# The first rows of a two-block transformer kernel are normalised by diagonal products, and TensorE is given 56 products of ones during the loads

## The edit

The normalised rows are no longer written before they are turned. VectorE writes three diagonals instead (the identity times each row's inverse root) and TensorE multiplies the unnormalised rows by them, as products and not as transposes. The bias lines follow behind these jobs, and while both are open the splits go no further than piece `in1_cq0`. 32 products of the block of ones, whose result nothing reads, run once the block is set, 12 more after the second tile of rows has landed, and 12 more after the square sums. The constants called `held` (408 KB) and the parameters called `final` (512 KB) are loaded by ScalarE's queue after the lines are stored, no longer at the start; VectorE waits for `held` before its next work behind the turned rows.

```diff
@@ TensorE @@
-            pe.wait_ge(sem("const_in"), 64)
+            def warm(count):
+
+                for _n in range(count):
+                    mm(psum[:, 7, 0:P], ones[:, :], ones[:, :], start=True, stop=True)
+
+            pe.wait_ge(sem("ones"), 1)
+            warm(32)
+            pe.wait_ge(sem("x1_in"), 16)
+            warm(12)
+            pe.wait_ge(sem("sq1"), 3)
+            warm(12)
+            taken[0] = 1
+            limit[0] = "in1_cq0"
+            pe.wait_ge(sem("norm1"), 3)
+            for k in range(KD):
+                ps = opened(f"h1_{k}")
+                cols = slice(P * k, P * k + P)
+                mm(ps[:, 0:META], one["Xm"][0:META, cols], turner_meta, start=True, stop=True)
+                for t in range(TT):
+                    last = mm(ps[:, META + P * t:META + P * t + P], X[:, t, cols], turners[:, t, :], start=True, stop=True)
+                closed(last, f"h1_{k}")
+                arrivals[k] = f"h1_{k}"
+            pe.wait_ge(sem("onehot_in"), 16)
             pe.wait_ge(sem("relneg"), 1)
             for v in range(2):
                 ps = opened(f"line{v}")
                 oh = cst("onehot").rearrange("p (v n) -> p v n", v=2)
                 a = PARAM["rel"][0]
                 closed(mm(ps[0:BH, 0:LINE], pbuf[0:33, a:a + BH], oh[0:33, v, :], start=True, stop=True), f"line{v}")
-            taken[0] = 1
-            pe.wait_ge(sem("norm1"), 2)
-            pe.wait_ge(sem("norm1_act"), 1)
-            Xn = one["Xn"].rearrange("p (t n) -> p t n", t=TT)
-            transposes_of(Xn, lambda k: f"h1_{k}", meta=one["Xnm"])
+            limit[0] = None
@@ ScalarE @@
             act.dma_start(cbuf[:, :], consts[:, 0:NCHELD]).then_inc(sem("const_in"), 16)
-            act.dma_start(att1["held"], consts[:, NCHELD:NEARLY]).then_inc(sem("const_in"), 16)
-            act.dma_start(att1["S"][:, 0:NLATE - NEARLY], consts[:, NEARLY:NLATE]).then_inc(sem("const_in"), 16)
             act.dma_start(pbuf[:, :], params[:, 0:NHELD]).then_inc(sem("const_in"), 16)
-            act.dma_start(att1["final"], params[:, NHELD:NPARAM]).then_inc(sem("final_in"), 16)
+            act.dma_start(att1["S"][:, 0:NLATE - NEARLY], consts[:, NEARLY:NLATE]).then_inc(sem("onehot_in"), 16)
...
             first_parts(1)
-            second_tile("1", jn)
+            turned_out(lambda k: f"h1_{k}", hT, ALL, lambda k: par("attn_norm")[:, k:k + 1])
             act.wait_ge(sem("meta_zero"), 2)
...
             act.dma_start(line_dram, att1["PTm"][0:BH, 0:2 * LINE]).then_inc(sem("lines_out"), 16)
-            turned_out(lambda k: f"h1_{k}", hT, ALL, lambda k: par("attn_norm")[:, k:k + 1])
+            act.dma_start(att1["held"], consts[:, NCHELD:NEARLY]).then_inc(sem("held_in"), 16)
+            act.dma_start(att1["final"], params[:, NHELD:NPARAM]).then_inc(sem("final_in"), 16)
             act.wait_ge(sem("lamsum"), 2)
@@ VectorE @@
+            dve.wait_ge(sem("const_in"), 32)
+            a = PARAM["rel"][0]
+            signal(V_.memset(pbuf[32:33, a:a + BH], NEG), "relneg")
             dve.wait_ge(sem("sq1"), 3)
             inv_rms(st[:, 4:7], st[:, 0:3], D, st[:, 24:27], st[:, 27:30], "rms1")
-            dve.wait_ge(sem("const_in"), 64)
-            a = PARAM["rel"][0]
-            signal(V_.memset(pbuf[32:33, a:a + BH], NEG), "relneg")
-            Xn = one["Xn"].rearrange("p (t n) -> p t n", t=TT)
-            signal(V_.tensor_scalar(Xn[:, 0, :], X[:, 0, :], st[:, 4:5], None, ALU.mult), "norm1")
-            signal(V_.tensor_scalar(one["Xnm"][0:META, :], one["Xm"][0:META, :], st[0:META, 6:7], None, ALU.mult), "norm1")
+            signal(V_.tensor_scalar(turner_meta, ident[0:META, 0:META], st[0:META, 6:7], None, ALU.mult), "norm1")
+            for t in range(TT):
+                signal(V_.tensor_scalar(turners[:, t, :], ident, st[:, 4 + t:5 + t], None, ALU.mult), "norm1")
...
             turned_rest(lambda k: f"h1_{k}", hT, ALL, lambda k: par("attn_norm")[:, k:k + 1])
+            dve.wait_ge(sem("held_in"), 16)
             dve.wait_ge(sem("lamexp"), 1)
```

More of the change, by code:

```diff
@@ L251, in build @@
         turners = scr[:, 0:TT * P].rearrange("p (t n) -> p t n", t=TT)
+        turner_meta = scr[0:META, TT * P:TT * P + META]
         relu2 = arena[:, 0:2048].rearrange("p (s n) -> p s n", s=4)
@@ L538, in need, with transposes_of @@
                     freed(pe, arrivals.pop(k))
-            def transposes_of(src, name_of, meta=None, turn_of=lambda k: ident, ks=range(KD)):
+            def transposes_of(src, name_of, ks=range(KD)):
                 for k in ks:
@@ L544, in transposes_of @@
                     ps = opened(name)
[L545 to L548, removed]
                     for t in range(TT):
-                        last = nc.tensor.transpose(ps[:, at + P * t:at + P * t + P], src[:, t, P * k:P * k + P], turn_of(k))
+                        last = nc.tensor.transpose(ps[:, P * t:P * t + P], src[:, t, P * k:P * k + P], ident)
                     closed(last, name)
@@ L828, in _ @@
             out1_part(2, 1, lambda: first_rows(0))
[L830 to L833, removed]
             tok = slice(0, SEQ)
@@ L1326, in half_sums @@
                         signal(square_sums(X[:, t, s_], 2 * nh + t, junk[:, t, s_]), tag)
-            def second_tile(which, dst):
-                act.wait_ge(sem("rms" + which), 1)
-                signal(A(dst[:, 1, :], X[:, 1, :], ACT.Copy, scale=st[:, 5:6]), "norm" + which + "_act")
             def exponentials(g):
@@ L1951, in _ @@
             signal(V_.memset(st[:, 2:3], 1.0), "meta_column")
+            dve.wait_ge(sem("const_in"), 32)
+            a = PARAM["rel"][0]
+            signal(V_.memset(pbuf[32:33, a:a + BH], NEG), "relneg")
             dve.wait_ge(sem("sq1"), 3)
             inv_rms(st[:, 4:7], st[:, 0:3], D, st[:, 24:27], st[:, 27:30], "rms1")
-            dve.wait_ge(sem("const_in"), 64)
-            a = PARAM["rel"][0]
-            signal(V_.memset(pbuf[32:33, a:a + BH], NEG), "relneg")
-            Xn = one["Xn"].rearrange("p (t n) -> p t n", t=TT)
-            signal(V_.tensor_scalar(Xn[:, 0, :], X[:, 0, :], st[:, 4:5], None, ALU.mult), "norm1")
-            signal(V_.tensor_scalar(one["Xnm"][0:META, :], one["Xm"][0:META, :], st[0:META, 6:7], None, ALU.mult), "norm1")
+            signal(V_.tensor_scalar(turner_meta, ident[0:META, 0:META], st[0:META, 6:7], None, ALU.mult), "norm1")
+            for t in range(TT):
+                signal(V_.tensor_scalar(turners[:, t, :], ident, st[:, 4 + t:5 + t], None, ALU.mult), "norm1")
             lam = par("lam").rearrange("p (r n) -> p r n", r=4)
             for n in range(2):
-                ins = V_.tensor_tensor_reduce(out=scr[:, 32 * n:32 * n + DQK], in0=lam[:, 2 * n, :], in1=lam[:, 2 * n + 1, :],
+                ins = V_.tensor_tensor_reduce(out=scr[:, 384 + 32 * n:384 + 32 * n + DQK], in0=lam[:, 2 * n, :], in1=lam[:, 2 * n + 1, :],
                                               scale=1.0, scalar=0.0, op0=ALU.mult, op1=ALU.add,
```

## What the kernel has to compute

```python
def rms_norm(x, g, eps=1e-6):
    xf = x.astype(jnp.float32)
    y = xf * lax.rsqrt(jnp.mean(xf * xf, axis=-1, keepdims=True) + eps)
    return (y * g.astype(jnp.float32)).astype(x.dtype)
...
hn = rms_norm(h, attn_norm[l])
proj = hn @ w_in[l]
...
bias = bias_tab[t5_bucket(q_pos[:, None], pos[None, :])]   # added to attention scores
lam = jnp.exp(jnp.sum(lp[0] * lp[1])) - jnp.exp(jnp.sum(lp[2] * lp[3])) + lam_init
```

## The kernel as it stood

| what | value |
|---|---|
| median of 3 runs (lowest, highest) | 961.72 us (958.26, 963.18) |
| profiled execution, its time / its span | 960.17 / 958.4 us |
| mean granted TensorE clock of the span | 0.994 |
| TensorE matmuls busy | 917.6 us (96%) |
| VectorE busy / ScalarE busy | 629.6 us (66%) / 464.7 us (48%) |
| TensorE busy in the first 20 us | 6.74 us |
| TensorE busy from 30 to 40 us | 10.00 us |

### Profiler output for the unedited kernel

The page is one execution under the profiler, slowest core; times in us unless marked ns, Lnnn a source line. Parts: engine busy times, 40 slices in busy tenths (PEclk is TensorE's granted clock), DMA queues, the critical chain, the costliest instruction groups (busy, mean ns, idle before and its releaser), DMA issues. The chain is left out here.

```text
span 958.4 us, 17499 instructions
## 1 busy us (share of the span) xinstructions
PE 917.6 (96%) x6858; PEld 819.3 (85%) x6858; DVE 629.6 (66%) x1339; ACT 464.7 (48%) x924; POOL 156.5 (16%) x111
## 2 busy tenths in 40 slices
PE   4999989999999999989999999999999999999998
PEld 1987678999999989879988898998888889999996
DVE  4567666665557587797997977545956665445543
ACT  5553564554445455374334674354454464454451
POOL 2000000000000007000975315000000023233221
PEclk9999999999999999999999999999999999999999
DMA  8540233475565544546542202022555546555551
GB/s 304 174 138 23 88 111 132 133 233 163 177 220 164 188 161 158 176 131 221 172 136 68 67 5 76 2 70 89 168 184 184 189 152 215 184 176 176 190 184 44
DMA packets 38678, 139.61 MB, mean 146 GB/s; under 512 B 4330, under 2 KB 4586, under 8 KB 38596
## 3 DMA queue, kind: packets, MB, share of 16 engines
q1 hardware_dynamic: 37184, 134.17, 42.6%
q10 hardware_dynamic: 884, 2.49, 0.8%
q0 software_dynamic: 528, 1.84, 0.6%
HBM read 137.39 MB, written 1.08 MB: 144 GB/s over the span
## 5 line engine op out<-in xcount | busy, mean ns | idle before, releaser
L1804 DVE TENSOR_TENSOR parts<-raw,parts 128x1024 fp32r<-128x1024 f32 (+2 forms) x225 | 286.7, 1310 | 143.0 <-ACT parts L1297 139.2
L1297 ACT ACTIVATE parts<-raw 128x1024 fp32r<-128x1024 f32 (+2 forms) x225 | 228.3, 1049 | 125.1 <-PE psum L531 95.9
L529 PE MATMUL psum<-hT,parts 128*128 128x256 f32 (+1 forms) x928 | 265.4, 286 | 3.4 <-DVE hT L1821 2.0
L530 PE MATMUL psum<-hT,parts 128*128 128x256 f32 (+1 forms) x928 | 264.0, 284 | 0.0
L531 PE MATMUL psum<-hT,parts 128*128 128x256 f32 (+1 forms) x928 | 262.3, 283 | 0.0
L529 PEld LDWEIGHTS psum<-hT,parts 128*128 128x128 f32 x928 | 176.3, 190 | 6.9 <-DVE hT L1821 2.9
L531 PEld LDWEIGHTS psum<-hT,parts 128*128 128x128 f32 x928 | 177.5, 191 | 0.0
L530 PEld LDWEIGHTS psum<-hT,parts 128*128 128x128 f32 x928 | 176.7, 190 | 0.6
L529 PE MATMUL psum<-parts,arena_r 128*128 128x512 f32 x344 | 135.1, 393 | 3.7 <-issue 3.0
L531 PE MATMUL psum<-parts,arena_r 128*128 128x512 f32 x344 | 134.0, 389 | 0.0
L530 PE MATMUL psum<-parts,arena_r 128*128 128x512 f32 x344 | 133.9, 389 | 0.0
(11 more groups left out here) (324 smaller groups left out, 1183.7 us busy)
## 6 DMA issues: line engine op xcount, KB each, us to landing
raw<-weights SPq DMA_DIRECT2D x247, 512.0 KB, 4.2
raw<-weights SPq DMA_DIRECT2D x4, 384.0 KB, 7.1
X<-x SPq DMA_DIRECT2D x2, 512.0 KB, 6.2
out<-X SPq DMA_DIRECT2D x2, 512.0 KB, 2.6
arena<-lines POOLq DMA_DIRECT2D x1, 768.0 KB, 9.5
cbuf<-consts ACTq DMA_DIRECT2D x1, 561.0 KB, 5.2
arena<-lines POOLq DMA_DIRECT2D x1, 544.0 KB, 7.3
arena<-params ACTq DMA_DIRECT2D x1, 512.0 KB, 8.7
```

The lines of the kernel that those rows point to most:

```text
L529: mm(ps, a, c, start=start, stop=False)
L530: mm(ps, a, d, start=False, stop=False)
L1297: signal(A(split_slot(name)[0], whole_piece, ACT.Copy), "first_parts")
L1804: signal(V_.tensor_tensor(second, whole_piece, first.bitcast(F32), ALU.subtract), "split_vector")
```

## Expected

A chain binds the first 30 us. Ones to 16 us, groups 3.7, lines 1.4, first piece to 23.9; constants until 26, then 0.75 and 1.16: second piece at 28.0, 1 us earlier. Forecast 960.8 us, 957.5 to 963.8.

## Timing with the edit

New time over old: 1.0056, so slower.

| | before | after |
|---|---|---|
| median (lowest, highest), 11 runs each | 960.64 us (958.26, 963.18) | 966.75 us (962.42, 967.91) |
| ratio after / before, 95% interval | | 1.0056 [1.0041, 1.0070] |
| profiled execution, its time / its span | 960.17 / 958.4 us | 965.80 / 964.0 us |
| mean granted TensorE clock of the span | 0.994 | 0.989 |
| TensorE matmuls busy | 917.6 us (96%) | 933.9 us (97%) |

The change makes the kernel 0.56% slower, about 5.4 us; the two medians differ by 6.1 us. The eleven times of the changed kernel lie in two groups: four from 962.4 to 964.5 us with a mean granted clock of 0.992 to 0.995, and seven from 965.8 to 967.9 us with 0.989 to 0.991; the profiled execution is one of the seven, so the slow stretches that it shows need not stand in the four. TensorE's busy time rises by 16.3 us, of which the products of ones alone are 14.17.

The account below looks back on a forecast made before the run.

Parts of the forecast that it names:

- the sum: First 30 us: the predicted times added up to the second weight piece's start, 28.0 us, 1 us earlier than before.
- The clock's fall: TensorE idle 4 us before the second piece, then slow 4 to 5 us: costs some 2 us, about 963.0; no separate chance.
- So what counts is when the second piece starts: TensorE is nearly always busy beyond its first piece, so the second piece's start, 29.0 us before, sets the time.
- There the gain stops: After the first piece: VectorE waits for held constants, issued near 22 us, 4 us to load; second piece starts at 28.0.
- The 56 end near 16 us: TensorE's start: products of ones at 0.44 us each, 0.22 at full pace, full pace 5.6 us after the first.
- The eight groups of 272 columns then take 3.7 us: TensorE after the ones: turning the rows by diagonal products takes 3.7 us, ahead of the bias lines' 1.4.
- The first piece runs at 0.124 us: TensorE's first weight piece, after the bias lines: products issued every 0.124 us, from 20.9 to 23.9 us.
- The strongest way to the other side: The same rival as The clock's fall: about 963.0 us; no separate chance, slower by over 0.5% had 0.05.

## Looking back

### Why the prediction was wrong

The prediction said 960.8 us, at most 963.8, most likely no change; the kernel takes 966.75 us, 0.56% more than before. Its base was 961.72 us, the median of three executions; over eleven that median is 960.64.

The main cause is the limit that the change puts on splitting ahead: while the turned rows and the bias lines are open, ScalarE and VectorE may split one weight piece, no longer five. TensorE then reaches its second piece before VectorE has split it, waits 2.69 us, and in the profiled execution its clock falls behind the wait. The prediction had this limit as the source of its gain. With the limit alone taken away the kernel took 960.62 us, as before the change (1.0000, interval 0.9991 to 1.0009), although the constants were as late as in the changed kernel. With the constants alone loaded early again and the limit kept, it took 964.37 us (1.0035, interval 1.0021 to 1.0050). So the limit costs time with the constants late and, as far as the comparison with the kernel before shows, with them early too. That the late constants cost 2.4 us where it stands is not clear of noise, and a kernel with neither was not run.

The step that failed in the sum is the price of the turned rows, 3.7 us where 7.7 were measured: behind the limit, all of it delays the second piece. The clock's fall, which the prediction kept as a rival, and a slow stretch near 55 us that it did not have, came on top. Step by step:

- "So what counts is when the second piece starts": too short a path. With the constants loaded early the second piece started at 28.81 us, 0.3 us earlier than before the change, and the kernel was still 0.35% slower. The limit delays the splits of four pieces, so their buffers come free late: the load of the seventh piece was issued at 28.3 us there, and at 19.6 before the change. TensorE met that delay as a wait of 2.71 us ahead of the first value product (1.05 before). The sum had nothing for this.
- "There the gain stops", the wait of VectorE for the 408 KB of constants as what sets the start of the second piece: right. They landed 3.7 us after their issue, where 4 was estimated.
- "The 56 end near 16 us": right; they ended at 15.1 us in this execution and at 16.3 in two others. They also do what was assumed: the lines took 1.43 us instead of 2.74 (13.27 to 16.01 us), and without the ones the kernel took 970.68 us.
- "The eight groups of 272 columns then take 3.7 us": wrong, and this term moved the sum. They took 7.7 us at full clock, longer than the transposes they replace (some 6.7 us, at the slow pace). For the 128-row products the price was right: with the eight 16-row products moved ahead of them, the sixteen took 0.47 us per pair, about what the sum gave a whole group. What was left out is the 16-row product ahead of each pair. Alternating cost 2.0 us over the eight groups, and the 16-row products took 0.235 us each even in a row. Each product leaves two records in the trace, and each record, of 16 columns or of 128, took some 0.118 us there, so a price per column fits only the large ones. The Trainium skill, TensorEngine Tiling (Array Packing), section Key Properties, says that changing the tiling mode drains TensorE, and gives no time for it; whether the 2.0 us are such a drain no run shows. The constants were therefore issued at 25.5 us and not near 22, and the second piece started at 31.70 and not at 28.0. No run has the groups at 3.7 us; moving the 16-row products ahead brought them to 5.65 us and the kernel to 964.62 us, which is not clear of noise against 966.75.
- "The first piece runs at 0.124 us": wrong in the profiled execution. The granted clock, at 1.00 until 24 us, fell to half behind the diagonal products and the lines, and the first 16 of the 24 products started some 0.23 us apart. That cost 1.5 us in the piece but nothing at its end, since the split came later still. Without the limit the same groups were followed by a piece at full clock, so the products alone do not force the fall.
- The strongest way to the other side, a clock that falls behind the idle time, was the right mechanism and was priced once, at 2 us. In the profiled execution it came twice: 1.3 us at the second piece and 1.5 us near 55 us. The second time stands behind a wait of 1.47 us that was 1.05 before; the longer wait goes back to a gap of 0.53 us between two VectorE operations (0.11 before), which the kernel without the limit has too.

The other executions agree with the split between wait and clock. With a mean granted clock of 0.993 or more the changed kernel took 962.4 to 963.6 us in three executions and the kernel before 959.0 to 962.0 in fourteen; the middle values lie 2.7 us apart, about the wait for the split. The rest of the loss stands in executions with a lower mean clock; when it fell in those without a trace is not known.

What stays open: why the clock fell behind those 1.47 us, and where the 0.53 us come from. Without the limit the wait was 1.48 us and the clock fell as well (0.50 from 52 to 54 us), in a kernel as fast as the one before. Also not tried is the limit alone in the kernel before.

And the gain that was hoped for? Even without the limit it is nil. The first piece starts at 25.49 us, 1.9 later than before, at full clock, and the sums of squares come 0.6 us earlier than before (37.45 and 38.09). Behind the value product's slow stretch the softmax row is 1.3 us late (68.69 and 67.37). The ones buy the pace; the slower diagonal products, the splits ahead of the copies and that slow stretch take it back.

### What to carry to other kernels

Work that is put off to shorten one chain comes back as somebody's next wait: look up what the consumer needs second, and which engine stands at a wait when it should be preparing that. A cap on work ahead also delays the buffers that the work would have freed, and with them the next loads: here a load was issued 8.7 us later, and the kernel was 0.35% slower although the first consumer no longer waited. When a small operation is set between large ones on TensorE, price the group from rows that alternate in the same way, not from its columns.

### What the runs showed of the hardware

- Float32 products of 16 rows between products of 128 rows took 0.96 us per group of one and two at full clock, against 0.235 us for the one and 0.47 us for the two when each kind stands in a row. A product leaves two records, and in a row each took some 0.118 us, with 16 columns as with 128.
- The granted clock fell to 1.2 GHz while TensorE showed as busy: 4.00 of 4.00 us from 20 to 24 us, then a clock of 0.57 in the next 4 us. The busy column alone does not tell when: in the kernel without the limit the same groups, as busy, were followed by a clock of 1.00 from 24 to 28 us.
- The pace follows the two levels: products of 272 columns started every 0.227 us at a granted clock of 0.50 and every 0.125 at 1.00. The Trainium skill, TensorE: Matmul & The Clock Gate, section What's actually happening, gives 1.2 GHz for the idle array and 2.4 GHz for the busy one; these rows agree. Ahead of the first fall the clock column can read 1.00 while the products run at the slow pace: every 0.228 us from 24 to 26 us in the kernel before.
- The end of the same 56 products of ones differed between profiled executions: 15.1 us in two of them, 16.3 us in the two others. The Trainium skill, TensorE: Matmul & The Clock Gate, section What's actually happening, says that the number of slow products at the start varies from run to run, which would fit.
- Ahead of the first value product TensorE waited 1.05 us in the kernel before, and its clock stayed at 1.00; in the kernels with the change, with or without the limit, it waited 1.46 to 2.71 us there, and the clock fell to half in each of their five profiles. Such a fall can cost more than the wait: with the constants early, the value product was 1.5 us late, and the softmax row behind that stage 4.3 us late, with the clock at half for 6 us between.
